# Ranked whole experts and groups of four experts interleaved half by half on one core

**Profile.** One profiled execution on the slowest core, in us unless ns is written; L12 is line 12 of the kernel. 1 busy time (PEld: TensorE's weight loads), 2 busy tenths in 40 slices (PEclk: granted clock), 3 DMA queues, 4 the chain that ended last, 5 costly groups with the idle time before them and its releaser, 6 DMA issues.

```text
span 1532.5 us, 19312 instructions
## 1 busy us (share of the span) xinstructions
PE 1449.0 (95%) x7156; PEld 1116.4 (73%) x7156; DVE 976.6 (64%) x1382; ACT 726.9 (47%) x994; POOL 141.7 (9%) x137
## 2 busy tenths in 40 slices
PE   6999999999999999999999999989999789999985
PEld 5787787888888788777787878777778678545532
DVE  5787767876777779767777787777546664011113
ACT  4645576454444463557645445444663354122221
POOL 0453000000000046200000000000000000000000
PEclk9999999999999999999999999999999899999998
DMA  7444333467676544433356767644333073899993
GB/s 305 166 150 163 129 127 132 161 239 293 237 293 252 201 165 154 148 138 138 110 184 221 297 228 293 259 176 147 127 110 111 1 290 136 334 421 421 419 420 153
DMA packets 45294, 323.75 MB, mean 211 GB/s; under 512 B 5265, under 2 KB 5393, under 8 KB 6673
## 3 DMA queue, kind: packets, MB, share of 16 engines
q1 hardware_dynamic: 38160, 277.89, 48.0%
q0 software_dynamic: 4608, 33.56, 5.7%
q10 hardware_dynamic: 2434, 11.07, 2.0%
HBM read 321.45 MB, written 1.05 MB: 210 GB/s over the span
## 4 chain that ended last, share of the span: by engine, by line
PE 77%; DVE 8%; DMA 5%; ACT 5%; issue 4%; ACTq 0%; SPq 0%; POOL 0%; DVEq 0%
PE PS L246 73%; DMA stage<-wexp 5%; PE PS L251 3%; DVE PR L278 1%; ACT S L260 1%; DVE w_lo L267 1%; ACT w_hi L260 1%; ACT L260 1%; DVE S L267 1%; DMA stage<-wall 1%; DVE S L278 1%; ACT PR L260 1%; DVE a_lo L278 1%; DVE PR L267 0%; DVE X L267 0%
## 5 line engine op out<-in xcount | busy, mean ns | idle before, releaser
L267 DVE TENSOR_TENSOR w_lo<-stage,w_hi 128x1024 fp32r<-128x1024 f32 x364 | 454.7, 1261 | 237.4 <-ACT w_hi L260 236.8
L260 ACT ACTIVATE w_hi<-stage 128x1024 fp32r<-128x1024 f32 x364 | 382.2, 1056 | 465.3 <-PE PS L246 459.7
L246 PE MATMUL PS<-w_hi,a_hi 128*128 128x512 f32 x1024 | 414.3, 405 | 17.3 <-DVE w_lo L267 9.0
L246 PE MATMUL PS<-w_lo,a_hi 128*128 128x512 f32 x1024 | 401.6, 392 | 0.0
L246 PE MATMUL PS<-w_hi,a_lo 128*128 128x512 f32 x1024 | 401.6, 392 | 0.0
L246 PEld LDWEIGHTS PS<-w_hi,a_hi 128*128 128x128 f32 x1024 | 193.6, 189 | 66.6 <-issue 11.7
L246 PEld LDWEIGHTS PS<-w_hi,a_lo 128*128 128x128 f32 x1024 | 193.5, 189 | 42.2
L246 PEld LDWEIGHTS PS<-w_lo,a_hi 128*128 128x128 f32 x1024 | 193.9, 189 | 38.1 <-issue 1.0
L308 POOL TENSOR_TENSOR st<-st,mhalf 128x8 f32<-128x8 f32 (+3 forms) x28 | 30.7, 1096 | 945.6 <-DVE st L274 945.2
L246 PE MATMUL PS<-stage,pack 128*32 128x512 f32 (+2 forms) x448 | 90.1, 620 | 5.8 <-DMA stage<-wexp 5.0
L246 PE MATMUL PS<-w_hi,h_hi 128*128 128x512 f32 (+1 forms) x224 | 91.6, 409 | 2.3 <-DVE h_lo L267 1.3
(11 more groups left out here) (253 smaller groups left out, 1802.9 us busy)
## 6 DMA issues: line engine op xcount, KB each, us to landing
stage<-wall SPq DMA_DIRECT2D x169, 1024.0 KB, 4.9
stage<-wexp SPq DMA_DIRECT2D x96, 1024.0 KB, 14.7
PR<-wada POOLq DMA_DIRECT2D x32, 1024.0 KB, 8.5
G<-gate_b ACTq DMA_DIRECT2D x2, 1536.0 KB, 8.4
lsm<-small ACTq DMA_DIRECT2D x3, 563.0 KB, 3.5
X<-x_in ACTq DMA_DIRECT2D x1, 1024.0 KB, 5.1
stage<-wall ACTq DMA_DIRECT2D x1, 1024.0 KB, 9.9
PR<-rows ACTq DMA_DIRECT2D x1, 1024.0 KB, 4.6
```

Of the source, the lines that this page charges most:

```text
L246: ins = self.e.matmul(out, lhsT, rhs, start=start, stop=stop, skip_group_check=True)
L260: self.tell(self.e.activation(out, in_, func, **kw), sem, chain)
L267: self.tell(self.e.tensor_tensor(out, a, b, op), sem, chain)
```

**Timings so far.**

| | us |
|---|---|
| median of three runs | 1533.89 (1528.65 to 1535.39) |
| profiled execution | 1534.3 |
| its span | 1532.5 |
| TensorE busy in the span | 1449.0 (95%) |
| VectorE busy | 976.6 (64%) |
| ScalarE busy | 726.9 (47%) |

**Task.**

```python
    combine = jnp.sum(jax.nn.one_hot(global_idx, N_EXPERTS, dtype=jnp.float32)
                      * weights[..., None], axis=1).astype(t.dtype)
    out = jnp.zeros_like(t)
    for e in range(N_EXPERTS):
        hid = jax.nn.silu(t @ w_gate[e]) * (t @ w_up[e])
        out = out + combine[:, e:e + 1] * (hid @ w_down[e])
    return out.reshape(B, S, D)
```

**Patch.** The fours 16 to 19, 20 to 23 and 24 to 27 now run beside the whole experts 1, 2 and 3, with the transfers of the two alternating unit by unit. The up products of a group are computed in two halves, one half of the contraction each, and its members write to their own column group of the array, so that one copy and four transposes serve the group. The staging places grow from 11 to 13 and are given to units by which was spent first. The low part of the tokens, which VectorE made, is made by GpSimd from tokens that ScalarE has scaled.

```diff
-GROUPS = [group for two in zip(SINGLES, FOURS[:2] + PAIRS[:2]) for group in two] + FOURS[2:] + PAIRS[2:]
-UP_ORDER = [i for group in GROUPS for i in group]
-GATHER = [0, 4, 1, 2, 5, 3]
-PACK_PLACE = {0: 0, 4: 1, 1: 2, 2: 0, 3: 2, 5: 1}
-EXPERT_PARTS = [(0, 0), (0, 1), (0, 2), (1, 0), (1, 1)]
-for i in range(1, WHOLE):
-    EXPERT_PARTS += [(i + 1, 0), (i + 1, 1), (i, 2)]
-for group, following in zip(GROUPS, GROUPS[1:] + [[]]):
-    EXPERT_PARTS += [(i, part) for i in following[:1] for part in range(2)]
-    EXPERT_PARTS += [(i, 2) for i in group]
-    EXPERT_PARTS += [(i, part) for i in following[1:] for part in range(2)]
+GROUPS = FOURS[:3] + SINGLES[:1] + FOURS[3:] + SINGLES[1:3] + PAIRS[:1] + SINGLES[3:] + PAIRS[1:]
+BESIDE = WHOLE - 1
+GATHER = [4, 5, 0, 1, 2, 3]
+PACK_PLACE = {4: 1, 5: 0, 0: 1, 1: 2, 2: 0, 3: 1}
+EXPERT_PARTS = [(0, 0), (0, 1), (0, 2), (1, 0)]
+for i, group in enumerate(GROUPS[:BESIDE], 1):
+    for part in range(3):
+        EXPERT_PARTS += [(i, part + 1)] if part < 2 else [(i + 1, 0)] if i < BESIDE else []
+        EXPERT_PARTS += [(e, part) for e in group] if part < 2 or i < BESIDE else []
+for group, following in zip(GROUPS[BESIDE - 1:], GROUPS[BESIDE:] + [[]]):
+    EXPERT_PARTS += [(i, 0) for i in following] + [(i, 2) for i in group] + [(i, 1) for i in following]
...
-STEP_AT = [(0, 3), (0, 4)] + [(i, place) for i in (1, 2) for place in range(5)]
-STEP_AT += [(WHOLE - 1, min(place, 4)) for place in range(EARLY - THIRD)]
-STEP_AT += [(g, place) for begin, n in ((1, 2), (4, 5), (7, 3)) for x in range(sum(step[0] == n for step in STEPS))
-            for g, place in ((begin + x // 2, x % 2),)]
+STEP_AT = [(1, place) for place in (0, 1, 2, 2, 4, 5, 6, 7)] + [(2, place) for place in (2, 3, 4, 5)]
+STEP_AT += [(3, place) for place in (2, 3, 4, 5, 6, 7)]
+STEP_AT += [(g, place) for g in (2, 3, 4, 5) for place in range(3)] + [(g, place) for g in (6, 7, 8) for place in range(2)]
...
-MORE, MOST = DENSE_UNITS + 6, DENSE_UNITS + 3 * WHOLE + 3
-def stage_of(u):
-    if u < MORE:
-        return u % STAGES
-    if u < MOST:
-        return (4, 5, 0, 1, 2, 3)[(u - MORE) % 6]
-    return (6, 1, 2, 3, 4, 7, 8, 9, 10, 5, 0)[(u - MOST) % 11]
-PLACES = [stage_of(u) for u in range(UNITS)]
+FRESH = {4: 0, 5: 1, 11: 2, 12: 3, 6: EXPERT_PARTS.index((WHOLE - 1, 1)), **{n: EXPERT_PARTS.index((WHOLE - 1, 2)) for n in (7, 8, 9, 10)}}
+def places():
+    there = [u % STAGES for u in range(DENSE_UNITS + FIXED * 3)]
+    spent = {n: DENSE_UNITS + x + FIXED * 3 - 4 if n in (4, 5, 11, 12) else DENSE_UNITS + x for n, x in FRESH.items()}
+    spent.update((there[u], u) for u in range(len(there) - STAGES, len(there)))
+    for u in range(len(there), UNITS):
+        n = min(spent, key=spent.get)
+        assert spent[n] < u
+        there.append(n)
+        spent[n] = u
+    return there
+PLACES = places()
...
-            (pr_at, 6144), (pr_at, 8192), (a_at, KD * T), (w_hi_at, 0), (w_hi_at, UNIT), (w_lo_at, 0), (w_lo_at, UNIT)))]
+            (pr_at, 6144), (pr_at, 8192), (a_at, KD * T), (w_hi_at, 0), (w_hi_at, UNIT), (w_lo_at, 0), (w_lo_at, UNIT),
+            (pr_at, 0), (csm_at, CONST_AT["cmask"][0])))]
...
-        def up_slots_pe(p, i):
-            c, bank, g = slots_of(i), product_bank(i), group_of(i)
-            beside = P // c
-            n, r = pack_of(i)
-            if GROUPS[g].index(i) > 1:
-                p.wait_ge("ex_copied", UP_ORDER.index(i) - 1)
-            for s in group_steps_at(g - 2, 0) + group_steps_at(g - 2, 1) + group_steps_at(g - 1, 0) + group_steps_at(g - 1, 1):
-                if step_bank(s) == bank:
+        def ups_before(g):
+            return 2 * sum(len(group) for group in GROUPS[:g])
+        def up_slots_pe(p, g, part):
+            c, bank = slots_of(GROUPS[g][0]), group_bank(g)
+            if part == 0:
+                for s in [x for x in range(EARLY) if g == 0 and STEP_AT[x][0] == 1 and step_bank(x) == bank]:
                     p.wait_ge(*step_read(s))
-            for part in range(2):
-                u = DENSE_UNITS + EXPERT_PARTS.index((i, part))
-                p.wait_ge(landed(u), landings(u))
-                for j in range(KD // 2):
-                    kt = KD // 2 * part + j
+                if g in (1, 2):
+                    p.wait_ge("y_lo", 2 * g)
+                for place in range(3):
+                    for s in group_steps_at(g - 2, place):
+                        p.wait_ge(*step_read(s))
+            for j in range(KD // 2):
+                kt = KD // 2 * part + j
+                for e, i in enumerate(GROUPS[g]):
+                    n, r = pack_of(i)
+                    u = DENSE_UNITS + EXPERT_PARTS.index((i, part))
+                    p.wait_ge(landed(u), landings(u))
                     p.wait_ge("pack_set", KD // 2 * GATHER.index(n) + kt // 2 + 1)
-                    rows = slice(kt % beside * c, kt % beside * c + c)
-                    p.mm(PS[rows, bank, :], packs[PACK_PLACE[n]][:, kt, r * c:(r + 1) * c], staged(u)[:, j * W:(j + 1) * W],
-                         kt < beside, kt >= KD - beside, sem="direct" if j == KD // 2 - 1 else None)
+                    p.mm(PS[e * c:(e + 1) * c, bank, :], packs[PACK_PLACE[n]][:, kt, r * c:(r + 1) * c],
+                         staged(u)[:, j * W:(j + 1) * W], kt == 0, kt == KD - 1, sem="direct" if j == KD // 2 - 1 else None)
         def turn_slots_pe(p, g):
-            for j, i in enumerate(GROUPS[g]):
-                c = slots_of(i)
-                p.wait_ge("ex_copied", UP_ORDER.index(GROUPS[g][-1] if len(GROUPS[g]) > 2 else i) + 1)
-                for k in range(4):
-                    out_, rows = PS[:, group_bank(g), (4 * j + k) * c:(4 * j + k + 1) * c], copied[j][:, k * P:(k + 1) * P]
-                    sem = "hid_turned" if k == 3 and i == GROUPS[g][-1] else None
-                    if c == P:
-                        p.turn(out_, rows, ident, sem=sem)
-                    else:
-                        p.mm(out_, rows, moe_const("two" if c == 64 else "four"), sem=sem)
+            p.wait_ge("ex_copied", g + 1)
+            for k in range(4):
+                p.turn(PS[:, group_bank(g), k * P:(k + 1) * P], copied[:, k * P:(k + 1) * P], ident,
+                       sem="hid_turned" if k == 3 else None)
...
+            expert_turn_pe(p, 0)
+            list_pe(p)
+            expert_down_pe(p, 0)
+            for i in range(1, WHOLE):
+                g = i - 1
+                up = up_halves_pe(p, i)
+                next(up)
+                if g:
+                    turn_slots_pe(p, g - 1)
+                steps_pe(p, steps_at(i, 0))
+                next(up)
+                if g:
+                    down_slots_pe(p, g - 1)
+                steps_pe(p, steps_at(i, 1))
+                next(up)
+                if g:
+                    block_sum_pe(p, g - 1)
+                steps_pe(p, steps_at(i, 2))
+                next(up)
+                steps_pe(p, steps_at(i, 3))
+                up_slots_pe(p, g, 0)
                 expert_turn_pe(p, i)
-                if i == 0:
-                    list_pe(p)
-                steps_pe(p, steps_at(i, 0))
-                if i == 0:
-                    expert_down_pe(p, 0)
-                if i + 1 < WHOLE:
-                    for h, _ in enumerate(up_halves_pe(p, i + 1)):
-                        if h < 3:
-                            steps_pe(p, steps_at(i, h + 1))
-                else:
-                    for place in (1, 2, 3):
-                        steps_pe(p, steps_at(i, place))
-                    up_slots_pe(p, WHOLE)
-                steps_pe(p, steps_at(i, 4))
-                if i:
-                    expert_down_pe(p, i)
-            full = None
-            for g, following in enumerate(GROUPS[1:] + [[]]):
+                steps_pe(p, steps_at(i, 4) + steps_at(i, 5))
+                expert_down_pe(p, i, 0)
+                steps_pe(p, steps_at(i, 6) + steps_at(i, 7))
+                expert_down_pe(p, i, 1)
+                up_slots_pe(p, g, 1)
+            for s in steps_of(WHOLE - 1):
+                p.wait_ge(*step_read(s))
+            for g in range(BESIDE - 1, len(GROUPS)):
+                more = g + 1 < len(GROUPS)
                 turn_slots_pe(p, g)
-                if following:
-                    up_slots_pe(p, following[0])
-                if full is not None:
-                    block_sum_pe(p, full)
-                    full = None
+                if more:
+                    up_slots_pe(p, g + 1, 0)
                 steps_pe(p, group_steps_at(g, 0))
                 down_slots_pe(p, g)
-                if len(following) > 1:
-                    for i in following[1:]:
-                        up_slots_pe(p, i)
-                    block_sum_pe(p, g)
-                else:
-                    full = g
-            block_sum_pe(p, full)
+                if more:
+                    up_slots_pe(p, g + 1, 1)
+                steps_pe(p, group_steps_at(g, 2))
+                block_sum_pe(p, g)
```

(263 more changed lines are left out.)

14 lines of the change are left out of this document (5 added, 9 removed).

**Predicted.** It took two close limits in the expert stage, TensorE's work and weight transfers. From 1533.9 us it took 10 us of waits and 19 us of matmuls, added 6 us of new waits: 1511 us, range 1496 to 1528.

**After the run.** The kernel now needs 1.4% less time.

The kernel after takes 1512.69 us (median of four runs, 1510.13 to 1515.90) against 1534.51 us, also a median of four; the ratio is 0.9858, with a 95% interval of 0.9834 to 0.9882: faster by 1.4%, clear of noise. The profiled execution has a span of 1512.9 us against 1532.5 us, 19.6 us less; it was the longest of the four runs after (1515.9 us), so it shows a little less than the 21.8 us between the medians.

What follows compares the result with a forecast made beforehand.

Steps and rivals of the forecast that it cites:

- The work taken from TensorE: Expert stage: 192 records of small summing matmuls give way to 32 transposes, so about 160 x 0.118 = 19 us go.
- The unused transfer time: Stretches from 1260 to 1320 us, where whole experts run: 34.6 us of transfer time unused, not collectable in full.
- The waits given back: TensorE's waits for expert weights: 5.8 us at the fours' up products, about as much for down products, 10 us in all.
- New in-order waits: ScalarE and VectorE: new waits from in-order execution, set against the gains at 6 us.
- Adding the terms: Whole forecast: waits, saved matmuls and new waits summed from the time before, 1533.9 - 10 - 19 + 6 = 1511 us.
- The way to a slower kernel: Staging: 15 transfers a round can't flow through eight places; at share 0.7 about 1543 us; chance of slower 0.09.
- The token split on GpSimd: Split of the tokens moved to GpSimd: claimed to be off the path, with no time counted for it.

**Why the prediction was right, and which of its steps were not.**

The prediction was 1511 us, within 1496 to 1528: 10 us of waits for weights and 19 us of matmuls given back, 6 us of new waits against them. Measured were 1512.7 us. The terms that it named are there, but it added them as if each stood alone; that both parts of the change came together, so that the work could count in full, is not in its sum, and the close hit owes something to luck.

**The main cause.** The kernel after is 21.8 us faster (1534.5 to 1512.7 us) because TensorE has 160 records of small matmuls less to run and because, at the same time, the transfers of the experts' weights start to run in full while the whole experts compute. Neither part does it alone. With the new group layout alone, whole experts still first, the ratio to the kernel before was 0.9991, no gain; with the whole change but the 160 records put back it was 0.9953, 7 us. Together they give 0.9858. With only half the bytes transferred, the layout alone took 1501.0 us and the kernel before 1521.2 us: there the matmuls' 20 us appear in full, without any interleaving, and the whole change took 1504.3 us, no less. With all bytes the layout alone issued its last transfer at 1492.0 us, as the kernel before did (1493.0), and the kernel after at 1469.2. So the saving in TensorE's work was the size of the gain, and the spread of transfers was the condition on which it could be had.

**The work taken from TensorE: right.** The prediction counted 160 records of small matmuls at 0.118 us each, 19 us. In the expert stage TensorE's busy time fell from 271.3 to 253.1 us, 18.2 us, with 161 records fewer, and putting 160 back raised it by 18.3 us.

**The unused transfer time: seen rightly.** The prediction named 34.6 us of transfer time unused between 1260 and 1320 us, and said that it couldn't be collected in full. The DMA share there rose from 0.31, 0.40 and 0.56 to 0.96, 0.99 and 0.99, and the last weights were issued 24 us earlier. What the prediction didn't see is what this is for: it booked it as 10 us of waits, when its chief use was to let the saved work count.

**The waits given back: 10 us forecast, 3.8 measured.** The prediction took 5.8 us of waits for weights from the row of the fours' up products and as much again for the down products. Of that 5.8 only 5.0 were for weights, 0.8 for ScalarE; with 5.6 us at the down products the sum, 10.6 us, was right all the same. But most did not go: 6.8 us are left. From 1338 to 1393 us the chain of the kernel after runs through transfers, and halving the bytes still took about 9 us from it.

**New in-order waits: 6 us forecast, 2.9 measured.** TensorE now waits 3.8 us for the low part of split weights, which VectorE makes, against 0.9 us. All waits other than those for weights grew by 2.4 us (idle time 16.3 to 14.9 us, of which 10.6 and 6.8 for weights). The two errors cancel by half: the forecast gave 10 + 19 - 6 = 23 us, the stage 3.8 + 18.2 - 2.4 = 19.6 us, which is the difference between the two profiled spans.

**Adding the terms: the step that failed in principle.** The prediction added work and waits as if each were worth its price anywhere. The run with the new group layout alone refutes this: with whole experts first it saves the same matmuls, and TensorE's waits for weights rose from 10.6 to 19.6 us. A sum by this reasoning would have given about 1515 us for it, and it took as long as the kernel before.

**The way to a slower kernel: the mechanism was real.** The prediction feared that the 15 transfers of a round (a whole expert and the four beside it; the third round has only ten by the code) couldn't flow through eight staging places, at a share of 0.7, and gave 1543 us for that; by its own terms it is 1549, as the 6 us of new waits were left out there. With eight places they do flow, at a share of 0.96 to 0.99 from 1260 to 1320 us. Without the two new places, six in that stretch, the share from 1240 to 1320 us was 0.82 and the time 1527.7 us, 13.8 us more than after by the ratios, yet still under the kernel before. The two places were worth nearly as much as the 160 records (14.6 us when put back).

**The token split on GpSimd: not isolated.** On VectorE it took 2.67 us, and there it came after the operation that released TensorE; on GpSimd it takes 4.94 us and ends at 1213 us, long before the first one-hot matmul at 1242 us. No run undid it alone. With half the bytes the whole change took no less than the new group layout alone (1504.3 and 1501.0 us), so nothing there shows a gain by it; its worth stays open.

The full rate of the queue, 420 to 422 GB/s at a share of 1.01, stands over long stretches in every kernel with all bytes. The Trainium skill, "DMA: Bandwidth & Descriptors", section "Where 436 GB/s comes from", gives 435 GB/s as the ceiling of the fabric for one core; the trace agrees, 3% below it. The same page's section "Specifications" lists about 358 GB/s as the limit of HBM for a core; the 421 GB/s of this core, the only one used, stand above that, and the measurement decides: here it is not the limit.

**What to carry to other kernels.**

When the work of the engine and the transfers of a stage are nearly equal in total (here TensorE busy 271 us before and 253 after, and 97.5 MB of weights, 232 us at 420 GB/s), price a saving stretch by stretch: where transfers limit, saved matmuls become waits, so move bytes ahead into the stretch that is heavy in matmuls first, or at the same time. A run with half the bytes and all the matmuls shows what the engine's work alone is worth. Count staging places too: a queue that is to run ahead needs places that come free early, and two more were worth 14 us here.

**What the runs showed of the hardware that was not expected.**

**After waits.** Waits for weights cost TensorE more than the waits themselves. With the new group layout alone, whole experts first, halving the bytes took about 31 us from the time, though only 19.6 us of waits for weights were listed. Matmuls also ran longer with all bytes: TensorE was busy 265.1 us in the stage, and 251.9 with half. Here are the fours' products, first with all bytes and then with half (groups by form, TensorE):

```profile
L245 PE MATMUL PS<-stage,pack 128*32 128x512 f32 x256 | 37.0, 619 | 6.4 <-DMA stage<-wexp 6.3
...
L245 PE MATMUL PS<-stage,slot_hid 128*32 128x512 f32 x128 | 20.9, 785 | 13.3 <-DMA stage<-wexp 13.3
```

```profile
L245 PE MATMUL PS<-stage,pack 128*32 128x512 f32 x256 | 29.1, 595 | 0.0
...
L245 PE MATMUL PS<-stage,slot_hid 128*32 128x512 f32 x128 | 15.4, 598 | 0.0
```

The same 384 records are busy 57.9 and 44.5 us. With all bytes the granted clock was 0.91 from 1320 to 1380 us and from 1440 to 1500 us, where the waits are; with half it was 1.00 from 1320 to 1480 us. After a wait of 2.5 us that ended at 1371.3 us the lower of the two levels, 1.2 GHz instead of 2.4, was granted for most of 8 us, and 16 records of down products took 3.04 and then 3.25 us, beside 1.92 us later at the full clock (windows, then timeline of TensorE, layout alone with all bytes):

```profile
1371.00:1375.00 4.00, 3.72 (x20) 1.36 (x20) 0.00 (x0) 0.64 (x1) 0.00 (x0) 0.62 1.02 424
1375.00:1379.00 4.00, 4.00 (x22) 1.62 (x21) 1.91 (x5) 0.05 (x1) 0.00 (x0) 0.53 1.00 412
```

```profile
1371.28 3.04 PE L245 MATMUL PS<-stage,slot_hid 128*32 128x512 f32 x16 [2.53 <-DMA stage<-wexp]
...
1376.05 3.25 PE L245 MATMUL PS<-stage,slot_hid 128*32 128x512 f32 x16
...
1461.38 1.92 PE L245 MATMUL PS<-stage,slot_hid 128*32 128x512 f32 x16
```

By an estimate from the windows the two stretches lack 0.09 x 120 = 10.8 us of full clock, so the clock can explain at most about 11 of the 13 us; how much of the rest is matmuls started one by one as weights land, these rows don't separate.

**After small matmuls.** The clock also fell where TensorE waited for nothing. In the kernel before with half the bytes the 32 records of a four's summing matmuls run from 1441.0 to 1444.7 us; weight loads (the second pair of numbers) fill the stretch, and the lower level follows, at a busy time of 2.00 of 2 us:

```profile
1442.00:1444.00 2.00, 2.00 (x20) 2.00 (x19) 0.00 (x0) 0.00 (x0) 0.00 (x0) 1.00 0.99 225
1444.00:1446.00 2.00, 2.00 (x16) 0.94 (x19) 0.78 (x4) 0.39 (x1) 0.00 (x0) 0.74 0.95 317
1446.00:1448.00 2.00, 2.00 (x13) 0.34 (x5) 0.10 (x1) 0.02 (x1) 0.00 (x0) 0.50 0.98 399
1448.00:1450.00 2.00, 2.00 (x16) 1.38 (x20) 0.00 (x0) 1.21 (x3) 0.00 (x0) 0.91 0.80 274
```

This happened after two of the four fours there. In the kernel after with the summing matmuls put back, too, the clock was 0.50 from 1278 to 1284 us behind 32 such records, and matmuls that take 0.39 us at the full clock took 0.63. So small matmuls can cost more than their own time: of the 20.2 us between the two layouts with half the bytes, by an estimate from such windows, 1.7 us of full clock after each of the two, some 3 us are the clock. What in them lets it fall, no run here shows.
